# First tile of an encoder layer: v first and loaded once, convolution branch beside u and the gates of branch B

### What does this kernel compute?

```python
xn = rmsnorm(x, g_pre_mix)
xa, ga, u, v, gates = split(xn @ w_in)
# branch A
xc, conv_new = causal_conv(xa, conv_prev, conv_w, conv_b)       # width 4
hseq, h_last = rglru(xc, h0, w_a, b_a, w_x, b_x, lam)           # block-diagonal gates, scan
o_a = (hseq * gelu(ga)) @ w_br_a
# branch B
vn = layernorm(gelu(v), ln_g, ln_b)
o_b = (gelu(u) * spatial_gate(vn, w_s, b_s)) @ w_br_b           # 128-position chunks
g_a, g_b = split(sigmoid(gates))
x = x + rmsnorm(((g_a * o_a + g_b * o_b) @ w_out), g_post_mix)
hn = rmsnorm(x, g_pre_ffn)
gate, up = split(hn @ w_ffn_in)
x = x + rmsnorm((silu(gate) * up) @ w_ffn_out, g_post_ffn)
```

### Which lines change?

In the first mixer, `v` comes first, row block by row block for each half of its weights, sample rows included, and each weight pair is fetched once. The convolution blocks then run beside `u` and the spatial products (blocks 0 to 3) and beside the first branch B gates and outputs (blocks 4 to 7). Gate and output weights are paired by two blocks of one matrix instead of a gate block with an output block, in all tiles; there, two blocks of one kind follow each other, and the tanh of a gate is taken as soon as its block is done. The first cast load waits for nothing, the second to fifth for row blocks 0 to 3 of `x`, and the later ones for row block 3; before, all but those of `xa` waited for row block 3. The constants of the Hawk gates and the small weights are read later, and the PSUM pools are 5 and 3 banks instead of 4 and 4. The sample rows' gates share one bank for each branch.

```diff
-POOLS = dict(a=(0, 1, 2, 3), s=(4, 5, 6, 7))
+POOLS = dict(a=(0, 1, 2, 3, 4), s=(5, 6, 7))
...
-         + [(g + m, r + m) for g, r in ((W_GTA, W_BRA), (W_GTB, W_BRB)) for m in range(8)]
-         + [(W_OUT + c, W_OUT + c + 1) for c in range(0, 8, 2)]
+         + [(b + c, b + c + 1) for b in (W_GTA, W_GTB, W_BRA, W_BRB, W_OUT) for c in range(0, 8, 2)]
...
-    if W_GTB <= pid < W_BRA:
+    if W_GTB <= pid < W_BRA or W_BRB <= pid < W_OUT:
...
-                        self.open[q] = self.load_pair(q, u == at, () if pid == W_XA else first_rows[:1]) if u <= at else None
+                        self.open[q] = self.load_pair(q, u == at, gate()) if u <= at else None
...
+            n_casts = [0]
+
+            def gate():
+                n = min(n_casts[0], NSUB)
+                n_casts[0] += 1
+                return first_rows[n - 1:n] if n else ()
...
-                     nbytes=1 << 19, after=first_rows[:1])
-
-            def gate_constants():
+                     nbytes=1 << 19, after=first_rows[NSUB - 1:])
+
+            def gate_loads():
                 wcast(0, wab[:], wa_in, [("wab",)])
                 wcast(1, wxb[:], wx_in, [("wxb",)])
+
+            def gate_constants():
+                mark = P.mark()
...
-                if i == 0 and s == NSUB - 1:
+                if i == 0:
                     first_rows.append(o)
...
+                def s_v0(h, s):
+                    if s == 0:
+                        S["v", h] = v_get(h)
+                    got = S["v", h]
+                    if s == NSUB:
                         b = sbank()
-                        unit(lambda k: xnT_s[:, k, :], 64, b, K_xnT_s)
-                        evac(64, b, gv_s[0:64, h * 512:(h + 1) * 512], [("gv_s", h)] + K_gv_s[2 * h:2 * h + 2], 0)
+                        v_unit(got, lambda k: xnT_s[:, k, :], 64, b, K_xnT_s)
+                        v_evac(64, b, gv_s[0:64, h * 512:(h + 1) * 512], [("gv_s", h)] + K_gv_s[2 * h:2 * h + 2], NSUB, h)
                         if h == 1:
-                            ln(64, 0, gv_s[0:64, :], [("gv_s", 0), ("gv_s", 1)] + K_gv_s, gv_s[0:64, :], K_gv_s)
+                            v_norm(64, NSUB, [(gv_s[0:64, :], [("gv_s", 0), ("gv_s", 1)] + K_gv_s, gv_s[0:64, :], K_gv_s)])
                             act(1024, vh_s[0:64, :], gv_s[0:64, :], AF.Copy, K_gv_s, K_vh_s)
-                            dve(1024, lambda e: e.tensor_tensor(out=gv_s[0:64, :], in0=gv_s[0:64, :], in1=lng_bc[0:64, :], op=ALU.mult),
-                                K_gv_s + K_hnT, K_gv_s)
-                            dve(1024, lambda e: e.tensor_tensor(out=gv_s[0:64, :], in0=gv_s[0:64, :], in1=lnb_bc[0:64, :], op=ALU.add),
-                                K_gv_s + K_hnT, K_gv_s)
-                            P.op("sp", lambda e: e.dma_start(out=vs_o, in_=gv_s[0:64, :]), reads=K_gv_s, dma_sem=vs_sem,
-                                 serial=True, cost=70.0, nbytes=1 << 18)
+                        return
+                    slot = (lambda n: (T8[:, n, :], ("T8", n)) if n < 4 else (sgt[:, n - 4, :], ("sgt", n - 4)))
+                    where = [slot(s), slot((4, 5, 0, 1)[s])]
+                    b = mbank()
+                    v_unit(got, lambda k: xnT[:, k, s * 128:(s + 1) * 128], 128, b, [("xnT", s)])
+                    v_evac(128, b, where[h][0], [where[h][1]], s, h)
+                    if h == 1:
+                        v_norm(128, s, [(where[x][0], [where[x][1]], VM[:, 2 * s + x, :], [("VM", 2 * s + x)]) for x in range(2)])
...
+                def g_tanh(bg, t):
+                    act(512, t[0], ps[:, bg, :], AF.Tanh, [("ps", bg)], [t[1]], table="tanh", scale=0.5)
...
+                def slot_b(m):
+                    if samp and m < 4:
+                        return (sgt[:, m, :], ("sgt", m)) if m < 2 else (tokf[:, (m - 2) * 512:(m - 1) * 512], ("tokf", m - 2))
+                    return T8[:, 2 * (m % 2), :], ("T8", 2 * (m % 2))
...
-                vu = [(0, 0), (0, 1), (1, 0), (1, 1)]
-                for c in range(NCH):
-                    add(U, lambda c=c: s_xa(c))
-                    if samp and c == 2:
-                        add(0, row_loads)
-                    if samp and c == 6:
-                        add(0, row_sums)
-                    if c % 2 == 0:
-                        add(2 * U, lambda c=c: s_v(*vu[c // 2]))
-                    if c >= 1:
-                        add(0.43, lambda c=c: s_gate(c - 1))
-                    if c % 2 == 0 and c >= 2:
-                        add(0, lambda c=c: s_exp((c - 2, c - 1)))
-                        add(U, lambda c=c: ga_then(c - 2))
-                        add(0, lambda c=c: scans((c - 2,)))
-                        add(U, lambda c=c: ga_then(c - 1))
-                        add(0, lambda c=c: scans((c - 1,)))
-                add(0.43, lambda: s_gate(7))
-                add(0, lambda: s_exp((6, 7)))
-                for c in (6, 7):
-                    add(U, lambda c=c: ga_then(c))
-                    add(0, lambda c=c: scans((c,)))
+                def a_tail(c):
+                    add(0, lambda: s_exp((c, c + 1)))
+                    for x in (c, c + 1):
+                        add(U, lambda x=x: ga_then(x))
+                        add(0, lambda x=x: scans((x,)))
+
+                def pair_of(fn, m):
+                    for x in (m, m + 1):
+                        add(U, lambda x=x: fn(x))
+
+                def u_sp(g):
+                    add(U, lambda: s_u(g))
+                    add(0.25, lambda: s_sp(g))
+
                 if samp:
+                    for h in range(2):
+                        for s in range(NSUB + 1):
+                            add(U, lambda h=h, s=s: s_v0(h, s))
+                        if h == 0:
+                            add(0, gate_constants)
+                    for c in range(NCH):
+                        add(U, lambda c=c: s_xa(c))
+                        if c == 0:
+                            add(0, gate_loads)
+                            add(0, row_loads)
+                            add(0, row_sums)
+                        if c >= 1:
+                            add(0.43, lambda c=c: s_gate(c - 1))
+                        if c < 4:
+                            u_sp(2 * c)
+                        else:
+                            pair_of(s_gb if c % 2 == 0 else s_ob, 2 * (c // 2 - 2))
+                        if c % 2 == 0 and c >= 2:
+                            a_tail(c - 2)
+                        if c < 4:
+                            u_sp(2 * c + 1)
+                        if c == 2:
+                            add(0, s_vs_out)
+                        if c == 4:
+                            add(0.5, s_sampU)
+                    add(0.43, lambda: s_gate(7))
+                    a_tail(6)
+                    pair_of(s_gb, 2)
                     add(0.5, s_sampA)
-                for g in range(8):
-                    add(U, lambda g=g: s_u(g))
-                    add(0.25, lambda g=g: s_sp(g))
-                if samp:
-                    add(0.5, s_sampU)
-                for m in range(NCH):
-                    add(U, lambda m=m: s_gb(m))
-                    if samp and m == 2:
-                        add(0, late_loads)
-                    add(U, lambda m=m: s_ob(m))
-                    add(U, lambda m=m: s_gA(m))
-                    add(U, lambda m=m: s_oa(m))
-                if samp:
+                    pair_of(s_ob, 2)
+                    add(0, late_loads)
+                    for m in (0, 2):
+                        pair_of(s_gA, m)
+                        pair_of(s_oa, m)
+                    for m in (4, 6):
+                        for fn in (s_gb, s_ob, s_gA, s_oa):
+                            pair_of(fn, m)
...
-            P.key = -0.5
-            gate_constants()
```

More of the change, by code:

```diff
@@ L485, in build_program @@
         stats = sb("stats", [128, 96])
-        st6 = sb("st6", [128, 2, 2, 6])
-        mvt = sb("mvt", [128, 2, 2])
+        st6 = sb("st6", [128, NSUB + 1, 2, 6])
+        mvt = sb("mvt", [128, NSUB + 1, 2])
         identb = sb("identb", [128, 128], BF16)
@@ L568, in mm, with act @@
                      reads=reads, writes=writes, cost=max(27.0, n / 2.4 + 2.5))
-            def act(n, out, in_, func, reads, writes, table=None, aps=0, accum=None, chain=None, **kw):
+            def act(n, out, in_, func, reads, writes, table=None, aps=0, accum=None, chain=None, after=(), **kw):
                 if accum is not None:
@@ L573, in act @@
                 P.op("act", lambda e: e.activation(out=out, in_=in_, func=func, **kw), reads=reads, writes=writes,
-                     cost=165.0 + 0.833 * n + 93.0 * aps + (190.0 if accum is not None else 0.0), table=table, chain=chain)
+                     cost=165.0 + 0.833 * n + 93.0 * aps + (190.0 if accum is not None else 0.0), table=table, chain=chain, after=after)
             def dve(n, fn, reads, writes, rate=1.0):
@@ L673, in create @@
```

(125 more changed lines are left out.)

### What did one profiled run look like?

How to read it: one execution, slowest core, us unless ns; L and a number is a source line. 1 busy time by engine, 2 the same in 40 slices (tenths; PEclk the granted TensorE clock), 3 DMA queues, 4 the chain that set the end, 5 groups by cost and what they waited for, 6 DMA issues and landing times.

```text
span 2170.7 us, 36559 instructions; the slowest of 8 cores (2157.4 to 2170.7 us)
## 1 busy us (share of the span) xinstructions
PE 2062.5 (95%) x10711; PEld 956.7 (44%) x10711; DVE 1125.8 (52%) x1569; ACT 971.6 (45%) x1528; POOL 504.0 (23%) x824
## 2 busy tenths in 40 slices
PE   4679999998999999999999999999999999999998
PEld 2235445434444444444444444444444444444543
DVE  4482776215683267623774167822676247742542
ACT  4571785114771167513863157611774136711311
POOL 3252342212341123211321122201321112201100
PEclk9789999999999999999999999999999999999999
DMA  8889678899898797989889687447854577446547
GB/s 174 206 175 197 175 169 150 163 231 268 243 192 177 219 275 184 180 205 273 247 216 259 194 258 240 145 155 228 272 182 148 172 240 250 154 149 210 191 166 234
DMA packets 197519, 443.03 MB, mean 204 GB/s; under 512 B 23120, under 2 KB 23184, under 8 KB 197328
## 3 DMA queue, kind: packets, MB, share of 16 engines
q1 hardware_dynamic: 174784, 359.62, 52.3%
q0 software_dynamic: 22544, 81.08, 23.6%
HBM read 468.14 MB, written 53.54 MB: 240 GB/s over the span
## 4 chain that ended last, share of the span: by engine, by line
PE 81%; DMA 9%; ACT 3%; issue 3%; DVE 2%; POOL 1%; SPq 0%; ACTq 0%; POOLq 0%; DVEq 0%
PE ps L567 80%; DMA mring<-wsc 3%; DMA fring<-wt 2%; DMA xpre<-xp 2%; DMA fring<-wsc 1%; PE ps L771 1%; ACT junk L573 1%; ACT L573 1%; DMA xres<-xp 1%; POOL stats L662 1%; DVE xres L798 0%; POOL stats L659 0%; ACT EE L573 0%; DVE XC L870 0%; DVE tokm L789 0%
## 5 line engine op out<-in xcount | busy, mean ns | idle before, releaser
L567 PE MATMUL ps<-hnT,fring 128*128 128x512 bf16 (+2 forms) x2880 | 629.0, 374 | 1.8 <-ACT sgt L573 0.9
L567 PE MATMUL ps<-xnT,mring 128*128 128x512 bf16 x2400 | 568.8, 383 | 16.3 <-ACT T L573 5.7
L567 PEld LDWEIGHTS ps<-hnT,fring 128*128 128x128 bf16 x2880 | 278.5, 98 | 330.6 <-issue 4.3
L573 ACT ACTIVATE T<-ps 128x512 f32<-128x512 f32 x259 | 152.2, 597 | 567.5 <-PE ps L567 549.2
L567 PEld LDWEIGHTS ps<-xnT,mring 128*128 128x128 bf16 x2400 | 231.0, 99 | 285.7 <-issue 30.4
L567 PE MATMUL ps<-fring,ffT 128*128 128x512 bf16 (+1 forms) x1416 | 341.8, 380 | 8.7 <-DMA fring<-wt 4.9
L1092 DVE SCALAR_TENSOR_TENSOR T<-T,ps 128x512 f32<-128x512 f32 x130 | 89.1, 687 | 354.6 <-PE ps L567 354.6
L1254 DVE SCALAR_TENSOR_TENSOR sgt<-sgt,ps 128x512 f32<-128x512 f32 (+2 forms) x182 | 122.6, 674 | 246.7 <-ACT sgt L573 243.8
L573 ACT ACT_TABLE_LOAD x167 | 214.3, 1283 | 35.1 <-PE ps L567 26.4
L567 PEld LDWEIGHTS ps<-fring,ffT 128*128 128x128 bf16 (+1 forms) x1416 | 135.6, 98 | 170.6 <-issue 18.9
L573 ACT ACTIVATE sgt<-ps 128x512 f32<-128x512 f32 (+2 forms) x182 | 107.1, 589 | 221.0 <-PE ps L567 201.1
(11 more groups left out here) (135 smaller groups left out, 1997.8 us busy)
## 6 DMA issues: line engine op xcount, KB each, us to landing
fring<-wsc SPq DMA_DIRECT2D x550, 256.0 KB, 4.0
mring<-wsc SPq DMA_DIRECT2D x488, 256.0 KB, 5.8
fring<-wt POOLq DMA_DIRECT2D x95, 512.0 KB, 9.3
mring<-wt POOLq DMA_DIRECT2D x58, 512.0 KB, 8.4
wsc<-fring SPq DMA_DIRECT2D x49, 512.0 KB, 10.5
xres<-xp SPq DMA_DIRECT2D x31, 512.0 KB, 10.1
yp<-xres SPq DMA_DIRECT2D x31, 512.0 KB, 6.5
xpre<-xp SPq DMA_DIRECT2D x29, 512.0 KB, 9.5
```

Of the source, the lines that this page charges most:

```text
L567: P.op("pe", lambda e: e.matmul(out, lhsT=lhsT, rhs=rhs, start=start, stop=stop), reads=reads, writes=writes, cost=max(27.0, n / 2.4 + 2.5))
L573: P.op("act", lambda e: e.activation(out=out, in_=in_, func=func, **kw), reads=reads, writes=writes, cost=165.0 + 0.833 * n + 93.0 * aps + ...
```

### How fast was the old version?

| what | value |
|---|---|
| median of 3 runs | 2175.12 us |
| the profiled execution, its own time | 2172.2 us |
| its span (slowest core, core 4) | 2170.7 us |
| spans of the 8 cores | 2157.4 to 2170.7 us |
| PE busy | 2062.5 us (95%) |
| VectorE, ScalarE, GpSimd busy | 1125.8, 971.6, 504.0 us |
| share of the chain that ended last: PE / DMA / ACT | 81% / 9% / 3% |

### What did the forecast say?

The first mixer, running alone until the next tile's transposes at 223.8 us, was taken as the path, its matrix engine waiting on weights and elementwise engines. Gains of 12, 7 and 5 us, less 2, gave 2153 us, range 2139 to 2168.

### Faster or slower?

The kernel now needs 0.84% less time.

The changed kernel takes 2155.63 us (median of 5 runs, 2150.17 to 2158.62); the ratio to the kernel before is 0.9916, 95% interval 0.9895 to 0.9937, so about 18 us less. The profiled execution took 2155.63 us, its slowest core (core 0) 2154.1 us, the eight cores 2138.7 to 2154.1 us. Some executions of the first kernel and of the experiments, up to 2548.61 us, ran with one die at a lower clock; every ratio, median and range of this and the following sections leaves them out.

The account below looks back on a forecast made before the run.

Parts of the forecast that it names:

- The gaps of the convolution branch: First mixer, window 140 to 160 us: gaps of 7.3 us, filled by matmuls of u and B gates; counted 7 us.
- The second fetch of `v`: First mixer: 24.5 us wait for half of v from the bf16 copy removed; 12 counted, DMA being busy with other loads.
- The earlier start: Start of the first mixer: v begins on the first row block of x, against a 14.0 us wait; counted 5 us.
- close to DMA-bound: First mixer: about 36 pairs of cast loads stay, the stretch is near the DMA limit, so not all idle PE time returns.
- The 2 us given back in later tiles: Later tiles: a loss of 2 us to fuller DMA and the new gate order.
- The strongest way to the other side: DMA sets the first mixer's pace, paired gate order costs 1 us in each of 7 later tiles: about 2182 us; slower 0.04.

Follow-up runs that it names:

- the first kernel: The kernel before the change, which the ratios of the changed kernel and of the follow-up runs are taken against.
- the same split order: Changed kernel with both halves of v for row blocks 0 and 1, then for 2, 3 and sample rows, weights fetched once: 2163.9 us, ratio 0.9936.

### Why was the prediction right, and which steps were not?

**The outcome.** 2153 us was forecast, 22 us less than before, and 2155.63 us measured. The measured gain, 18 us by the ratio (0.9916), was made in the first mixer alone: its last branch A matmul ends at 201.3 us instead of 219.0 us (medians of the cores), and the tiles behind it keep that lead.

**The main cause** is that matmuls of `u` and of the branch B gates fill the gaps of the convolution branch, 14 us. That `v` comes first and is loaded once is the other part, 7 us, and `v` first is the condition for it, since a spatial product needs all of `v`. Step by step: with `v` first and once, but the other stages in the old order, the kernel had 0.9967 of the time of before, 7 us less; with the interleaving added, and no block repeated, 0.9902, a further 14 us; the changed kernel, which repeats two blocks, 0.9916, 3 us more (not clear of noise). In the interleaved order PE was busy for 85.5 of the 100 us from 60 to 160 us, and in the old order, with `v` first, for 73.1 us, at nearly equal VectorE work (75.4 and 73.3 us). The first step of 7 us also holds the release of the loads row block by row block, the pairing of gate and output weights, the 5 and 3 PSUM banks and the later small loads. None of these was taken back in the old order, so their shares of the 7 us are open.

The Trainium skill, page Perfetto Trace Analysis, section Optimization Strategy, says that where the most contended engine changes over a kernel, interleaving the regimes may help. The runs agree here: the 14 us.

**The gaps of the convolution branch were counted at 7 us, read from one window; the interleaving measured 14 us.** That term was sized too small, for two reasons. The idle time of one 20 us window stood for a branch that runs over five of them: in the kernel before, core 4, PE was busy for only 66.3 of the 100 us from 60 to 160 us. And the clock was not counted. With the interleaving the last branch A matmul ended at 188.7 instead of 204.9 us; about 9 us of this are idle time (18.9 instead of 28.3 us) and 6 us are PE's busy time for the same weight matmuls (143.7 instead of 149.7 us), at a mean granted clock of 0.95 instead of 0.92 of 2.4 GHz. In the kernel before these matmuls took 152.1 us, at 0.89. The changed kernel, with the repeated blocks, is at 153.4 us: what the clock gave back, the repeat took.

**The second fetch of `v` was counted at 12 us, half of the 24.5 us that the chain of the kernel before waits for it.** What the first kernel's order alone paid for it was not run. A piece of the chain is not a wait of PE: up to 300 us on core 4 of the kernel before, PE's own waits for that fetch and for cast loads were

```profile
PE ps L567 <- DMA mring<-wt: 5.2, 1, 5.2
PE ps L567 <- DMA mring<-wsc: 1.5, 2, 1.0
```

(us in all, times, longest): 1.5 us for the fetch itself. For most of the 24.5 us PE worked or waited for something else. `v` first and once gained 7 us net without the interleaving, with a first matmul that came 3.5 us later. In the changed order the fetch is worth 24 us: 1.0045 of the time of before with it, 0.9936 in the same split order without it. Its price is not its bytes. The fetched blocks hold eight of the ten places of a ring, so that the cast loads behind them wait for PE (7.75 and 20.16 us on one core) and 20 instead of 26 have been issued by 130 us. PE then waits 13.5 us for a cast load and 12.3 us for a bias row whose load is issued 34 us later than in the changed kernel.

**The earlier start was counted at 5 us; the first weight matmul came 4 us later, at 27.6 instead of 23.6 us.** This step was wrong. `v` needs only one row block to begin, but the transposes of all four row blocks and of the sample rows still stand ahead of it in PE's order, and the chain waits 19.08 us for the sample rows, since cast loads are now released while rows are in transit. With the release as before the first matmul was at 22.8 us again, and yet the kernel took 0.9955 of the time of before, some 8 us more than the changed one (uncertainty about 7). PE then waited for cast loads behind `v` (5.7 and 3.7 us at the longest on one core; none in the changed kernel) and later for the next tile's weights. So the release seems to be a part of the gain, but not through the start; which of these waits makes the difference is open.

The Trainium skill, page DMA: Bandwidth & Descriptors, section Queues, rings and completion order, says that each DMA engine takes turns between the queues that have work, packet by packet. The rows of `x` and the cast loads are issued from different queues, and the traces agree in that the rows are slowed: the sample rows take 18.8 us from issue to landing with the cast loads released row block by row block, and 13.1 us with them held back (medians of the cores).

**The repeated blocks were not seen.** The prediction took the matmuls as unchanged. The stage list calls the branch B gate and output of blocks 2 and 3 twice: 80 instead of 64 matmuls on `gsT`, and with the gates 32 of 512 and 32 of 64 columns, about 7.8 us of PE. Without them the time fell by 2.9 us only (2152.72 us, intervals overlapping): PE's idle time up to the end of tile 1's mixer rose from 63.9 to 69.6 us. The DMA engines are full from 160 to 200 us, but the prediction's "close to DMA-bound" does not explain it: the longest wait for the next tile's rows fell from 6.7 to 2.0 us. The saved time came back in several smaller waits and, from the last branch A matmul to the normalised output of the first mixer, in a mean granted clock of 0.93 instead of 1.00.

**The 2 us given back in later tiles did not appear**: the lead over the kernel before is 17.0 us when the first mixer's output has been normalised and 19.0 us seven tiles later. The strongest way to the other side, 2182 us by DMA pace throughout the first mixer and a slower gate order in later tiles, did not come about.

So the total was close partly by luck, because errors cancelled. In the terms of the runs, the single fetch together with the start was counted at 17 us and brought 7; the interleaving was counted at 7 us and brought 14; later tiles were counted at a loss of 2 us and lost nothing; the repeat, not counted, cost about 3 us. That makes 22 us forecast and 18 us measured.

### What carries over to other kernels?

Where one stretch waits on the elementwise engines and the next runs matmuls without a gap, move independent matmuls of the second into the first. Size this by the idle time summed over all windows of the stretch, not by one window (here half of the first mixer's idle time came back, 42.4 to 21.1 us), and look at the granted clock too. Price a second fetch by the ring places that it holds and the loads queued behind them, not by the piece that it takes in the chain. After a rewritten stage list, count each kind of matmul in the trace against what the shapes need: a repeated block leaves the result right, and PE's busy share, 95% with and without it, does not show it.

### What did the runs show of the hardware that was not expected?

2.1 MB fetched again from memory (eight blocks of 256 KB), beside some 442 MB that the changed kernel moves on a core in all, cost 24 us, through a queue of loads that stood for 7.75 and 20.16 us for ring places, and a small load that was issued late. In the window from 100 to 120 us the DMA share fell to 0.34 and the granted clock to 0.78; with one fetch in the same order they were 0.99 and 1.00.
